# Reordering the two borders of a SwiGLU feed-forward: first weight splits, one block sum on GpSimd, product order, and the end of each down-projection group

### What is the reference?

```python
x = layer_norm(ALPHA * x + (1 + g1) * mix, ln1_g, ln1_b)
h = layer_norm(x) * (1 + sc2) + sh2
gate, up = jnp.split(h @ w_ffn_up, 2, axis=-1)
ffn = (jax.nn.silu(gate) * up) @ w_ffn_down
x = layer_norm(ALPHA * x + (1 + g2) * ffn, ln2_g, ln2_b)
```

### What was edited?

- Of the first pair's up weights, the high parts (ScalarE, `ffn_hi`) were made in the step of tile 7 ahead of its normalisation, and are now made at the head of the step of tile 8; the rests (VectorE, `ffn_lo`) were made at the end of the step of tile 7 and after the first statistics of tile 8, and are now both made after the residual addition of tile 8.
- Two whole blocks (TB2, TB4) of the activation sums go from VectorE to GpSimd, which makes them ahead of the weight sums; the rests of the sums and ScalarE's copies are reordered.
- The product with S2 and TB2 goes ahead of the one with the first weight block in every pair.
- The loads of the gate rows, the norm's rows and the first three tiles of the residual, which were issued one by one at down steps 7 to 13, are all issued at step 7.
- At the end of the first two down-projection groups VectorE normalises the tiles there, and makes the next group's first rest only after the second tile's evacuation; before, it made the first rest ahead of the first tile's evacuation and put off the second and third normalisation to steps 4 and 5 of the next group.

```diff
--- before.py
+++ after.py
@@ -77,7 +77,7 @@
     "hid_in1": ("bc", 16 * NB5), "f_tile": ("s5_y", 3 * NB5), "d_hi": ("s5_x1", 3 * NB5), "d_lo": ("y_out", 3 * NB5),
...
     "st_lo": ("a_mm", NB5), "st_mm": ("y_mm", NB5), "st_p1": ("ph_ready", NB5), "st_u": ("s5_gelu", NB5), "st_sil": ("s5_d", NB5),
-    "st_mul": ("s5_g", NB5), "t_f": ("bl_evac", 2 * NB5), "t_hi": ("k_evac", 2 * NB5),
+    "st_mul": ("s5_g", NB5), "t_f": ("bl_evac", 2 * NB5), "t_hi": ("k_evac", 2 * NB5), "t_p": ("s5_x", 2 * NB5),
     "f_p": ("g_EB", TILES), "y_ready": ("g_sc2", TILES), "o_g1": ("g_sc", TILES), "f_g2": ("g_L", LV * TILES),
...
 
@@ -1613,14 +1613,14 @@
 
...
                 n = tile_rows(t)
+                if isinstance(t, int) and t == PTILES:
+                    for j in range(2):
+                        act.wait_ge(on["wo_mm"], since("wo_mm", PTILES + j))
+                        ffn_hi(act, 0, j)
                 if not (isinstance(t, int) and t > PTILES - 2):
...
                     modulate(t - 2)
-                if isinstance(t, int) and t == PTILES - 1:
-                    for j in range(2):
-                        act.wait_ge(on["wo_mm"], since("wo_mm", PTILES + j))
-                        ffn_hi(act, 0, j)
                 act.wait_ge(on["o_rs"], since("o_rs", t * 2 + 2))
...
                 act.wait_ge(on["o_T"], since("o_T", t - 1))
@@ -1659,9 +1659,10 @@
                 dve.scalar_tensor_tensor(out=xt[0:n, s, :], in0=xt[0:n, s, :], scalar=ALPHA, in1=otmp[0:n, :],
...
                 dve.wait_ge(on["o_r"], since("o_r", t + 1))
+                if isinstance(t, int) and t == PTILES:
+                    for j in range(2):
+                        ffn_lo(dve, 0, j)
                 stats(xt[0:n, s, :], n, 0, t * 4 + 2, on["o_mv"])
-                if isinstance(t, int) and t == PTILES:
-                    ffn_lo(dve, 0, 1)
                 dve.wait_ge(on["ln1_rows"], 32)
...
                 dve.scalar_tensor_tensor(out=xt[0:n, s, :], in0=xt[0:n, s, :], scalar=stat[0:n, 0, 12:13], in1=ln1r[0:n, 0, :],
@@ -1676,8 +1677,6 @@
                                          op0=ALU.mult, op1=ALU.add).then_inc(on["x1_ready"], 1)
...
                 stats(xt[0:n, s, :], n, 1, t * 4 + 4, on["o_mv"])
-                if isinstance(t, int) and t == PTILES - 1:
-                    ffn_lo(dve, 0, 0)
 
...
             split_h2(PTILES - 1)
@@ -1747,7 +1746,7 @@
         XB, YB, ZB = (0, 1), (6, 7), (2, 5)
...
         TB1, TB3, TB4, TB2 = range(4)
-        PRODUCTS = (("a", (0, 0), XB, "b", (0, 0)), ("s", S2, YB, "t", TB2), ("s", S1, ZB, "t", TB1), ("s", S3, YB, "t", TB3),
+        PRODUCTS = (("s", S2, YB, "t", TB2), ("a", (0, 0), XB, "b", (0, 0)), ("s", S1, ZB, "t", TB1), ("s", S3, YB, "t", TB3),
                     ("a", (0, 1), XB, "b", (1, 0)), ("a", (1, 1), YB, "t", TB4), ("s", S4, ZB, "b", (1, 1)))
...
         nth = lambda i, n: (i - 2) * NPR + n
@@ -1858,7 +1857,7 @@
             sp.wait_ge(on["w_lo"], R_FF + 4)
...
             pairs(sp, turn)
-            sp.wait_ge(on["st_mm"], since("st_mm", nth(FB - 1, 1) * 2 + 2))
+            sp.wait_ge(on["st_mm"], since("st_mm", nth(FB - 1, 0) * 2 + 2))
             for n in range(2):
...
             down_load(2)
@@ -1871,13 +1870,11 @@
                 if n == 7:
...
                     sp.dma_start(g2r[:, 0, :], mod_row_of(0, G2_AT, P)).then_inc(on["g2_row"], 16)
-                if n == 8:
                     sp.dma_start(g2r[0:DEC_SEQ, 1, :], mod_row_of(1, G2_AT, DEC_SEQ)).then_inc(on["g2_row"], 16)
-                if n in (9, 10):
-                    r = n - 9
-                    sp.dma_start(ln2r[:, r, :], I["ln_rows"][2 + r:3 + r, :].to_broadcast([P, D_MODEL])).then_inc(on["ln2_rows"], 16)
-                if n in (11, 12, 13):
-                    x1_load(n - 11)
+                    for r in range(2):
+                        sp.dma_start(ln2r[:, r, :], I["ln_rows"][2 + r:3 + r, :].to_broadcast([P, D_MODEL])).then_inc(on["ln2_rows"], 16)
+                    for t in range(3):
+                        x1_load(t)
                 if g and k in (2, 5, 6):
...
                 if g and k in (9, 10, 11):
@@ -1888,6 +1885,11 @@
                 sp.wait_ge(on[f"y_st{s}"], since(f"y_st{s}", 16 * (TILES // 3)))
...
         def ffn_pool(pool):
+            pool.wait_ge(on["h2_lo"], since("h2_lo", TILES))
+            pool.wait_ge(on["wo_mm"], since("wo_mm", TILES))
+            for n, (kh, nh) in ((TB2, (1, 1)), (TB4, (1, 0))):
+                rows, cols = blk(kh, nh)
+                pool.tensor_tensor(Tf[:, n, :, :], hT_hi[:, rows, cols].bitcast(F32), hT_lo[:, rows, cols].bitcast(F32), ALU.add).then_inc(on["t_p"], 1)
             pool.wait_ge(on["mm"], MM_FF + 6)
...
             def weight_sums(i, m):
@@ -1991,11 +1993,11 @@
                 for n, (kind, at, banks, against, b) in enumerate(PRODUCTS):
...
                     if first and against == "t":
-                        pe.wait_ge(on["t_f"], since("t_f", {TB2: 9, TB1: 10, TB3: 11, TB4: 12}[b]))
+                        pe.wait_ge(on["t_f"], since("t_f", {TB1: 7, TB3: 8, TB2: 9, TB4: 10}[b]))
                     for c in range(2):
-                        if n == 1 and not first:
+                        if n == 0 and not first:
                             pe.wait_ge(on["st_u"], since("st_u", before + (7 + c)))
-                        if n == 0:
+                        if n == 1:
                             if first:
...
                             else:
@@ -2067,18 +2069,18 @@
                 ffn_hi(act, 1, j)
...
                 silu(0, c)
+            turned(TB1, 3)
+            for c in range(3):
+                silu(1, c)
+            turned(TB3, 4)
+            turned(TB2, 5)
             act.wait_ge(on["mm"], MM_FF + 6)
...
                 st_hi(act, 2, 2, n)
-            turned(TB2, 6)
-            turned(TB1, 6)
-            for c in range(3):
-                silu(1, c)
-            turned(TB3, 6)
+            turned(TB4, 6)
             act.wait_ge(on["mm"], MM_FF + 12)
...
                 st_hi(act, 2, 2, n)
-            turned(TB4, 8)
 
...
                 last = isinstance(i, int) and i == FB - 1
@@ -2093,7 +2095,7 @@
                 if not (isinstance(i, int) and i == 2):
...
                 for c in range(2):
-                    act.wait_ge(on["st_mm"], since("st_mm", nth(i, 0) * 2 + (c + 1)))
+                    act.wait_ge(on["st_mm"], since("st_mm", nth(i, 1) * 2 + (c + 1)))
                     act.activation(chunk(p1, c), ps[XB[c]][:, 0:NC], ACT.Copy).then_inc(on["st_p1"], 1)
...
                 st_hi(act, i, m, 6)
@@ -2124,9 +2126,10 @@
                 rows, cols = blk(kh, nh)
...
 
-            def less(out, a, b, after):
+            def less(out, a, b, after, pool=0):
 
                 dve.wait_ge(on["t_f"], since("t_f", after))
+                dve.wait_ge(on["t_p"], since("t_p", pool))
                 dve.tensor_tensor(Tf[:, out, :, :], Tf[:, a, :, :], Tf[:, b, :, :], ALU.subtract).then_inc(on["t_f"], 1)
...
             def rest(n, after):
@@ -2143,23 +2146,21 @@
             multiply(0, 0)
...
             less(TB1, TB3, TB1, 2)
-            whole(TB2, 1, 1)
             multiply(0, 2)
-            less(TB3, TB2, TB3, 4)
-            less(TB2, TB2, TB1, 5)
-            whole(TB4, 1, 0)
-            less(TB4, TB4, TB2, 7)
+            less(TB3, TB2, TB3, 3, 1)
+            less(TB2, TB2, TB1, 4)
+            less(TB4, TB4, TB2, 5, 2)
+            rest(TB1, 1)
+            rest(TB3, 2)
+            rest(TB2, 3)
             for n in range(2):
                 st_lo(dve, 2, 2, n)
-            rest(TB2, 1)
-            rest(TB1, 2)
             multiply(1, 0)
             multiply(1, 1)
-            rest(TB3, 3)
+            rest(TB4, 4)
             multiply(1, 2)
...
                 st_lo(dve, 2, 2, n)
-            rest(TB4, 4)
 
...
                 last = isinstance(i, int) and i == FB - 1
@@ -2178,7 +2179,7 @@
                 u = (i - 2) * 10
...
                 dve.wait_ge(on["st_p1"], since("st_p1", (i - 2) * 2 + 2))
-                add(U2, p1, YB, 1)
+                add(U2, p1, YB, 0)
                 st_lo(dve, i, m, 5)
...
                 add(U3, p1, YB, 3)
@@ -2230,38 +2231,34 @@
                                          op0=ALU.mult, op1=ALU.add).then_inc(on["y_ready"], 1)
...
             for g in range(3):
-                a, b, c = range(3 * g, 3 * g + 3)
                 for k in range(AHEAD, FB):
                     down_lo(dve, g * FB + k)
-                    if g and k < AHEAD + 2:
-                        norm(b - 3 if k == AHEAD else c - 3)
                 if g == 0:
...
                     dve.wait_ge(on["f_g2"], since("f_g2", 2))
+                a, b, c = range(3 * g, 3 * g + 3)
                 ahead = iter(range((g + 1) * FB, (g + 1) * FB + AHEAD)) if g < 2 else None
...
 
-                down_next()
                 scaled(a)
                 residual(a)
-                if g == 2:
-                    norm(a)
+                norm(a)
```

(10 more changed lines are left out.)

### Where does the old version spend its time?

The page is one execution under the profiler, slowest core; times in us unless marked ns, Lnnn a source line. Parts: engine busy times, 40 slices in busy tenths (PEclk is TensorE's granted clock), DMA queues, the critical chain, the costliest instruction groups (busy, mean ns, idle before and its releaser), DMA issues.

```text
span 1552.6 us, 26934 instructions
## 1 busy us (share of the span) xinstructions
PE 1480.0 (95%) x9867; PEld 1368.3 (88%) x9867; DVE 927.0 (60%) x1493; ACT 597.6 (38%) x1374; POOL 498.6 (32%) x606
## 2 busy tenths in 40 slices
PE   5899898999989999999989999999999999999995
PEld 3799898988979999988879999999999998888774
DVE  5518374754357676778869555555555554564745
ACT  6433233335354545543463323333332333334240
POOL 4889867650032322232323222221222200000101
PEclk8899999999989999999999999999999999999998
DMA  9332233334334233252231222222222148566571
GB/s 330 95 100 56 82 95 97 103 91 138 82 116 155 90 112 128 89 172 82 86 91 57 84 77 78 81 83 67 72 76 82 49 143 292 167 241 211 185 228 52
DMA packets 158623, 183.10 MB, mean 118 GB/s; under 512 B 12576, under 2 KB 121920, under 8 KB 158528
## 3 DMA queue, kind: packets, MB, share of 16 engines
q1 hardware_dynamic: 155648, 170.11, 35.6%
q10 hardware_dynamic: 2880, 11.72, 1.9%
HBM read 144.87 MB, written 35.76 MB: 116 GB/s over the span
## 4 chain that ended last, share of the span: by engine, by line
PE 64%; DVE 3%; ACT 2%; issue 2%; POOL 1%; POOLq 0%; ACTq 0%; DVEq 0%
PE bank L2027 27%; PE bank L1951 17%; PE bank L1062 3%; PE bank L1067 3%; PE bank L1066 2%; PE bank L1561 2%; PE bank L269 2%; PE bank L1521 2%; ACT hp L1608 1%; PE bank L1096 1%; PE bank L1080 1%; PE bank L1037 1%; PE bank L1087 1%; PE bank L1089 1%; PE bank L1088 1%
## 5 line engine op out<-in xcount | busy, mean ns | idle before, releaser
L2027 PE MATMUL bank<-Tlo,rh 128*128 128x272 f32 x640 | 184.7, 289 | 0.0
L2027 PE MATMUL bank<-Thi,rh 128*128 128x272 f32 x640 | 184.2, 288 | 0.0
L2027 PE MATMUL bank<-Thi,rl 128*128 128x272 f32 x640 | 184.0, 288 | 0.0
L269 PE MATMUL bank<-hT_hi,whi 128*128 128x384 f32 (+1 forms) x504 | 167.7, 333 | 14.9 <-ACT rawrow L2447 4.2
L269 PE MATMUL bank<-hT_hi,wlo 128*128 128x384 f32 (+1 forms) x504 | 165.5, 328 | 0.0
L269 PE MATMUL bank<-hT_lo,whi 128*128 128x384 f32 (+1 forms) x504 | 165.5, 328 | 0.0
L1951 PE MATMUL bank<-wd_lo,hid_hi 128*128 128x512 f32 (+1 forms) x396 | 154.2, 390 | 0.0
L1951 PE MATMUL bank<-wd_hi,hid_hi 128*128 128x512 f32 (+1 forms) x396 | 154.2, 389 | 0.0
L1951 PE MATMUL bank<-wd_hi,hid_lo 128*128 128x512 f32 (+1 forms) x396 | 154.1, 389 | 0.0
L2050 DVE TENSOR_TENSOR wd_lo<-wd_raw,wd_hi 128x1024 fp32r<-128x1024 f32 x66 | 80.6, 1222 | 110.3 <-ACT wd_hi L2042 110.3
L2027 PE MATMUL bank<-hT_lo,rh 128*128 128x272 f32 x480 | 138.5, 289 | 0.0
(11 more groups left out here) (411 smaller groups left out, 3762.4 us busy)
## 6 DMA issues: line engine op xcount, KB each, us to landing
wd_raw<-w_down SPq DMA_DIRECT2D x66, 512.0 KB, 3.7
wada<-w_ada SPq DMA_DIRECT2D x12, 2048.0 KB, 8.1
raw<-w_up SPq DMA_DIRECT2D x40, 512.0 KB, 5.0
hid<-sil SPq DMA_DIRECT2D x40, 272.0 KB, 2.1
wraw<-w_in SPq DMA_DIRECT2D x21, 512.0 KB, 4.5
rows<-convrow ACTq DMA_DIRECT2D x16, 577.5 KB, 3.0
hid_raw<-hid SPq DMA_DIRECT2D x44, 192.0 KB, 3.8
stg<-rows SPq DMA_DIRECT2D x9, 768.0 KB, 5.4
```

Source lines behind the costliest of these rows:

```text
L269: last = nc.tensor.matmul(ps[banks[c]][:, 0:cw], w[:, slot, k * P:(k + 1) * P], a[:, k, c0:c0 + cw], start=(k == 0 and n == 0), stop=(k == ...
L2027: last = pe.matmul(ps[banks[c]][:, 0:NC], w[:, ks], a, start=(n < 3 and k == 0 and p == 0), stop=(k == 3 and p == 2), skip_group_check=True)
```

### How long did it take before?

| | |
|---|---|
| time, median of 3 (lowest, highest) | 1554.7 us (1554.65, 1557.77) |
| the profiled execution, its time and its span | 1554.65 us, 1552.6 us |
| TensorE (PE) busy | 1480.0 us, 95% |
| VectorE (DVE) busy | 927.0 us, 60% |
| ScalarE (ACT) busy | 597.6 us, 38% |
| GpSimd (POOL) busy | 498.6 us, 32% |
| block products of the up projection (L2027) begin | 844.35 us |
| down projection (L1951) begins | 1265.94 us |
| mean granted clock of TensorE | 0.98 |

### What did the forecast say?

TensorE was taken to bound the kernel before and after; 3.4 + 1.5 + 8 + 0.5 = +13.4 us on 1554.7 us gave 1568.0 us, between 1560 and 1573 us.

### What happened to the run time?

The kernel now needs 1.6% more time.

The changed kernel takes 1578.82 us (median of 4, 1576.69 to 1579.96) against 1555.53 us before: 1.0155 times as long, 95% interval 1.0141 to 1.0169, or 23.3 us by the medians. All 13 of its executions lie between 1576.69 and 1583.17 us. The profiled execution has a span of 1577.6 us, 25.0 us more than before. TensorE is busy for 1489.1 us, VectorE for 921.1, ScalarE for 595.5 and GpSimd for 505.1; the mean granted clock of TensorE is 0.974 instead of 0.98.

The account below looks back on a forecast made before the run.

Parts of the forecast that it names:

- The borders: Down-projection group ends: first rests of the next group come only after VectorE's normalisation; 4 us a border, 8 us for two.
- The first weights: First up products: high parts made behind the normalisation ending at 790.58 us, so TensorE starts later by 3.4 us.
- The sums on GpSimd and the order around them: Block products: two blocks on GpSimd ahead of S2 relieve a VectorE nobody waited for; +1.5 us.
- The 843: Block products: GpSimd's S2 sum, behind two blocks of 2176, put at about 843 us against a start at 844.
- The burst of loads: Down projection, step 7: the loads issued together may add 0.5 us.
- The range: Whole kernel: forecast time between 1560 and 1573 us around 1568.0 us, slower at 0.90.

### Why was the prediction wrong?

The prediction said slower, which came true, but by 13.4 us, with 1573 us as its upper bound, and the kernel takes 1578.8 us, 23.3 us more than before. The cause: nearly every part of the change lets TensorE, which had work with hardly a break, wait for operands, and behind the longer waits it works for some microseconds at a granted clock of 0.50. In the profiled execution (25.0 us more) 2.6 us are the longer wait for the first weights and 2.7 us the slower clock behind it, 5.7 us the longer wait ahead of the block products, with the stretch up to it, and 1.9 us the slower clock behind that wait, 3.3 us the burst of loads, 7.4 us the two borders between groups of the down projection, and 1.3 us lie ahead of the change.

**The borders, predicted 8 us, measured 7.4: right.** VectorE was to evacuate, add, normalise and evacuate again before it made the next group's first rests. The stretches over the two borders grew from 89.8 and 90.1 to 93.7 us each. With the old order of VectorE alone put back they took 90.3 and 90.1 us, and with the new order alone put into the kernel before they took 93.4 and 93.6 us and the time was 1.0056 times as long (1.0038 to 1.0075).

**The first weights, predicted 3.4 us, measured 2.6 + 2.7: the wait was right, its price too low.** The step that failed here is the silent assumption that TensorE goes on after a wait as fast as before. It stood still for 4.9 us instead of 2.4, and then the granted clock was 0.50 from 793 to 797 us and 0.72 from 797 to 801, and 48 matmuls took 11.27 us instead of 8.56. With the weights split in their old places the wait was 2.3 us, these matmuls took 8.59 us at a clock of 1.00, and the time fell by 5.7 us. The price could be read from the kernel before: behind its wait of 4.1 us at 812 us the clock was 0.75 over 4 us, and 48 matmuls took 8.6 us that at their later spacing of 0.146 us would take 7.0 (an estimate).

**The sums on GpSimd and the order around them, predicted 1.5 us, measured 7.6: the step that failed most.** The prediction gave VectorE, relieved of two additions, no cost at all, and let the block products wait only for a sum of weights on GpSimd, at about 843 us. That sum started at 834.87 and was not what TensorE waited for. (The 843 cannot be worked out again from a rate of 3.48 us for 512 columns, by which the two blocks would take 29.6 us; they took 10.7.) TensorE waited for a rest made by VectorE, and VectorE was late because it had stood: two of its rests of 1.22 us each took 5.7 and 5.9 us, each held behind one of GpSimd's additions, which took 4.8 and 5.9 us. The prediction took a GpSimd sum of 3.48 us beside a busy VectorE as a slow GpSimd, and did not ask what VectorE pays. The kernel before shows that VectorE pays too, in the same kind of addition without GpSimd's sums (two in 4.76 us) and beside them (one in 3.51):

```profile
814.39 4.76 DVE L2125 TENSOR_TENSOR Tf<-hT_hi,hT_lo 128x2176 f32<-128x2176 f32 x2
...
822.33 3.51 DVE L2125 TENSOR_TENSOR Tf<-hT_hi,hT_lo 128x2176 f32<-128x2176 f32 x1
```

With the two additions given back to VectorE the rests took 1.22 us, TensorE's wait fell from 5.0 to 1.8 us with the clock at 1.00 behind it, and the time from the start of the up products' third chunk to the end of the block products was 5.5 us less. The other 2.1 us of the 7.6 stayed; they can come from the new order of VectorE's rests, which puts three of 2.4 us each ahead of the one that TensorE waits for, but no run put that order back. With the old order of the products alone the wait stayed at 4.9 us. The page SBUF — State Buffer of the Trainium skill, section "Who interferes with whom", states that an operation of VectorE with two inputs in SBUF contends with one of GpSimd that reads SBUF, that the lock on the shared ports is exclusive, and that the order of issue decides which of the two blocks. The trace agrees: GpSimd's additions started 0.2 and 1.1 us ahead of the rests, and the rests took 11.6 us together instead of 2.4; each ended about 1.1 us after the addition that it met.

**The burst of loads, predicted 0.5 us, measured 3.3 and, in other runs, up to 7.** The prediction named the burst, and the term was mis-sized. Seven transfers, six of them new there, stood ahead of the load of step 8, which took 11.31 us from its issue, with the DMA engines at 407 GB/s in the last 4 us before TensorE ran dry; TensorE used up its prepared steps and waited 2.9 us. In the runs with other parts of the change undone the wait at that place was 2.6 to 4.2 us, and the stretch took 84.6 to 88.8 us; where the wait was 3.8 or 4.2 us the clock behind it fell, to 0.50 in two runs and to 0.67 over 4 us in a third. With the loads one by one the stretch took 81.8 us, as before the change, and the time fell by 4.1 us.

**The range.** Terms that share one mechanism erred together: every wait was counted at its length, and none with what it sets off. The medians of the single undone parts lie 5.7, 4.9, 4.1 and 1.8 us below the changed kernel, 16.5 of 23.3 us. By the ratios, each to the kernel before timed beside it, they come to 6.1, 5.4, 5.4 and 3.9, 20.8 of 24.1 us. Executions of one kernel differ enough to blur such sums: the stretch with the burst varied by up to 4 us between the profiled executions, and in one run the wait for the first weights was 2.5 us longer for a reason that stays open. The shares above rest on the stretches, which do add up.

### What carries over to other kernels?

Where TensorE has no breaks, count a new wait with the slower clock that can follow it, read from a place where the trace already shows a wait; here such a place lay 23 us behind the first weights. An engine beside VectorE is no spare room for additions over SBUF: ask which of the two will stand while the other works, and take that from the longest instruction and not from the busy share. Extra transfers put together ahead of the next operand load delay it, so compare their sum with the prepared steps.

### What did the runs show of the hardware?

- One GpSimd addition of 128x2176 takes about 4.8 to 5.9 us, and a VectorE subtraction of 128x1024 that starts just behind it takes 5.7 to 5.9 us instead of 1.22. Where long operations of VectorE meet short ones of GpSimd both are slower: a GpSimd addition of 128x512 took 3.48 us there and about 1.3 us in the steady part, and a VectorE addition of 128x2176 took 3.51 us instead of 2.4.
- TensorE's granted clock after its waits: 1.00 after 2.3 to 2.9 us; 0.50, for some microseconds, after 4.9 us at the first weights, after 5.0 us at the block products, and after 3.8 and 4.2 us at the burst. After the wait of 4.1 us for tile 8's activations it was 0.50 over 4 us in the changed kernel and 0.75 in the kernel before. After the wait of 1.8 us at the block products, and after those of 1.6 and 1.2 us at the borders, it stayed at 1.00.
- Seven transfers in a row ran at 403 to 407 GB/s over 4 us in three of the traces, and the operand load behind them took 11.31 us, where the median of these loads was 3.7 in the kernel before.
